# VectorE finishes the gathered rows alone; GLU and C products stay in PSUM; the affine row and the sigmoid move to ScalarE

## The diff under test

VectorE keeps the two GLU products and the C product with its sum in PSUM instead of in SBUF, so the bank is handed back after the last of them. The third GLU quad is taken ahead of the end of the convolution rows, and the loops over quads and C blocks are unrolled. The affine row of the layer norm and its sigmoid become sixteen activations on ScalarE, with scale and bias per channel. The output products no longer wait for the last C block as a whole: their second half waits for its high and low parts. In the tail VectorE multiplies row, root and norm weights in one operation; GpSimd's product and ScalarE's scaling go. The reload of the residual waits for the convolution rows instead of the last C block.

```diff
--- before.py
+++ after.py
@@ -194,7 +194,7 @@
         FIRST = {
             "pe": ("down_done",),
             "act": ("glub_out", "down_act"),
-            "dve": ("glua_out", "glu_m", "co_out0", "co_out1", "wo_out0", "wo_out1",
+            "dve": ("glua_out", "co_out0", "co_out1", "wo_out0", "wo_out1",
                     "down_dve"),
         }
 
@@ -361,7 +361,7 @@
             load(0, f[0], cols(wo, 0, 256), 256)
             load(1, f[1], cols(wo, 256, 256), 256)
 
-            sp.wait_ge(sem("co_out1"), 1 + 2)
+            sp.wait_ge(sem("yb_done"), 1)
             sp.dma_start(at(HT, KD * N), xt_dram).then_inc(sem("xt_keep"), 16)
             with sp.Fori(0, 3) as i:
                 load(0, i + (f[0] + 1), cols(wo, i * 512 + 512, 256), 256)
@@ -402,10 +402,10 @@
             for j in range(NT):
                 sp.wait_ge(sem("y_done"), j + 1)
                 if j < 2:
-                    sp.dma_start(o_["y_prompt"][0, j * TOK:(j + 1) * TOK, :], o[:, j, 0, :]).then_inc(sem("out_sp"), 16)
+                    sp.dma_start(o_["y_prompt"][0, j * TOK:(j + 1) * TOK, :], o[:, j, 1, :]).then_inc(sem("out_sp"), 16)
                 else:
-                    sp.dma_start(o_["y_prompt"][0, 192:256, :], o[0:64, j, 0, :]).then_inc(sem("out_sp"), 16)
-                    sp.dma_start(o_["y_sample"][0], o[64:96, j, 0, :]).then_inc(sem("out_sp"), 16)
+                    sp.dma_start(o_["y_prompt"][0, 192:256, :], o[0:64, j, 1, :]).then_inc(sem("out_sp"), 16)
+                    sp.dma_start(o_["y_sample"][0], o[64:96, j, 1, :]).then_inc(sem("out_sp"), 16)
             sp.wait_ge(sem("out_sp"), 64)
 
         @block.gpsimd
@@ -517,11 +517,6 @@
                         out=yg[:, j, r, :], out_offset=None, in_=slots_dram[:, :],
                         in_offset=bass.IndirectOffsetOnAxis(ap=idx[:, r, j:j + 1], axis=0),
                     ).then_inc(sem(f"rows_in{j}"), 16)
-
-            po.wait_ge(sem("back_in"), 32)
-            for j in range(NT):
-                po.wait_ge(sem("sum_done"), j + 1)
-                po.tensor_tensor(yg[:, j, 1, :], yg[:, j, 0, :], at(GF, D, rows=TOK), ALU.mult).then_inc(sem("gained"), 1)
 
         @block.tensor
         def _(pe):
@@ -560,7 +555,7 @@
 
             x_ready = [((sem("x_high"), 2), (sem("x_high"), 4)), ((sem("x_low"), 2), (sem("x_low"), 4))]
             u_ready = [[(sem(n), half + 1) for half in range(2)] for n in ("u_high", "u_low")]
-            m_ready = [[(sem(n), half + 1) for half in range(2)] for n in ("m_high", "m_low")]
+            m_ready = [[(sem("m_high"), half + 1) for half in range(2)], [(sem("co_out1"), 1 + half + 1) for half in range(2)]]
 
             pe.wait_ge(sem("consts"), 5)
             nat = at(XNAT, NT, KD, P, rows=TOK)
@@ -749,7 +744,6 @@
                     split_products(w_high, 1 + t, i * 2 + (CO_AT + t), KC, 512, y_high, y_low, [pb[:, 4 * t + c, 0:N] for c in range(4)])
 
             pe.wait_ge(sem("co_out0"), 1 + 2)
-            pe.wait_ge(sem("co_out1"), 1 + 2)
             with pe.Fori(0, 4) as i:
                 for t in range(2):
                     pe.wait_ge(sem(f"wo_out{t}"), 1 + i)
@@ -1127,7 +1121,7 @@
 
             def glu_gates(q):
                 act.wait_ge(sem("block_done2"), glu_fill[0] + q + 1)
-                act.wait_ge(sem("glu_m"), 1 + q)
+                act.wait_ge(sem("glua_out"), 1 + q)
                 act.activation(at(SBT2, 4, N), pb[:, 4:8, 0:N], ACT.Sigmoid).then_inc(sem("glub_out"), 1)
 
             high(w_high, 0, glu_fill[1], GLU_AT + 1)
@@ -1144,7 +1138,12 @@
             glu_gates(2)
             high(w_high, 2, glu_fill[0] + 3, GLU_AT + 6)
             act.wait_ge(sem("ln_rows"), 2)
-            act.activation(at(SQ, KC, CW), vp[:, :, 0:CW], ACT.Sigmoid).then_inc(sem("ln_act"), 1)
+            for func, out in ((ACT.Sigmoid, at(SQ, KC, CW)), (ACT.Identity, vp[:, :, 0:CW])):
+                if func == ACT.Identity:
+                    act.wait_ge(sem("ln_act"), 1 + KC)
+                for c in range(KC):
+                    act.activation(out[:, c, :], vp[:, c, 0:CW], func, scale=cv[:, c_lg + c:c_lg + c + 1],
+                                   bias=cv[:, c_lb + c:c_lb + c + 1]).then_inc(sem("ln_act"), 1)
             high(w_high, 0, glu_fill[1] + 3, GLU_AT + 7)
             glu_gates(3)
             with act.Fori(0, 2) as i:
@@ -1271,10 +1270,6 @@
                                accum_out=at(RT + 4 * j, 1, rows=TOK)).then_inc(sem("ss_done"), 1)
                 act.wait_ge(sem("var"), j + 3)
                 act.activation(at(RT + 4 * j + 1, 1, rows=TOK), at(RT + 4 * j, 1, rows=TOK), ACT.Sqrt).then_inc(sem("root"), 1)
-                act.wait_ge(sem("scale_done"), j + 1)
-                act.wait_ge(sem("gained"), j + 1)
-                act.activation(yg[:, j, 0, :], yg[:, j, 1, :], ACT.Copy, scale=at(RT + 4 * j + 1, 1, rows=TOK))\
-                    .then_inc(sem("y_done"), 1)
             act.wait_ge(sem("vout"), 32)
             act.wait_ge(sem("fin_dma"), 64)
 
@@ -1609,10 +1604,9 @@
             def glu_products(q):
                 dve.wait_ge(sem("block_done0"), glu_fill[1] + q + 1)
                 dve.wait_ge(sem("glub_out"), 1 + q + 1)
-                v.tensor_tensor(sb, pb[:, 0:4, 0:N], sb, ALU.mult).then_inc(sem("glua_out"), 1)
-                dve.wait_ge(sem("glua_out"), 1 + q + 1)
-                quad = bass.ds(q * 4, 4)
-                v.tensor_tensor(m_all[:, quad, :], sb, sg[:, quad, :], ALU.mult).then_inc(sem("glu_m"), 1)
+                quad = slice(4 * q, 4 * q + 4)
+                chain(v.tensor_tensor(pb[:, 0:4, 0:N], pb[:, 0:4, 0:N], sb, ALU.mult))
+                v.tensor_tensor(m_all[:, quad, :], pb[:, 0:4, 0:N], sg[:, quad, :], ALU.mult).then_inc(sem("glua_out"), 1)
 
             glu_products(0)
 
@@ -1635,40 +1629,32 @@
             chain(v.tensor_tensor(sd, sd, t3, ALU.mult))
             dve.wait_ge(sem("ln_act"), 1)
             chain(v.tensor_tensor(vp[:, :, 0:CW], vp[:, :, 0:CW], sd.unsqueeze(1).to_broadcast([P, KC, CW]), ALU.mult))
-            for c in range(KC):
-                chain(v.tensor_scalar(vp[:, c, 0:CW], vp[:, c, 0:CW], cv[:, c_lg + c:c_lg + c + 1],
-                                      cv[:, c_lb + c:c_lb + c + 1], ALU.mult, ALU.add))
             dve.sem_inc(sem("ln_rows"), 1)
-            dve.wait_ge(sem("ln_act"), 2)
+            glu_products(2)
+            dve.wait_ge(sem("ln_act"), 1 + 2 * KC)
             sq = at(SQ, KC, CW)
             yb = y_full[:, :].rearrange("p (k n) -> p k n", n=N)
             chain(v.tensor_tensor(yb[:, :, 0:TP], vp[:, :, 0:TP], sq[:, :, 0:TP], ALU.mult))
             chain(v.tensor_tensor(yb[:, :, TP:N], vp[:, :, SMP:CW], sq[:, :, SMP:CW], ALU.mult))
             chain(v.tensor_scalar(y_high[:, :], y_full[:, :], 1.0, None, ALU.mult))
             v.tensor_tensor(y_low[:, :], y_full[:, :], y_high[:, :], ALU.subtract).then_inc(sem("yb_done"), 1)
-            with dve.Fori(2, 4) as i:
-                glu_products(i)
-            dve.wait_ge(sem("glu_m"), 1 + 4)
-            with dve.Fori(0, 2) as i:
-                chain.enter(i, 4)
+            glu_products(3)
+            dve.wait_ge(sem("glua_out"), 1 + 4)
+            for i in range(2):
                 for t in range(2):
-                    q = bass.ds(i * 8 + 4 * t, 4)
+                    q = slice(i * 8 + 4 * t, i * 8 + 4 * t + 4)
                     mh, ml, mf = (x[:, :].rearrange("p (k n) -> p k n", n=N)[:, q, :] for x in (m_high, m_low, m_full))
-                    qb = bass.ds(i * 8 + 4 * t + KD, 4)
-                    dve.wait_ge(sem(f"block_done{1 + t}"), co_fill[t] + i + 1)
-                    v.tensor_tensor(sb, pb[:, 4 * t:4 * t + 4, 0:N], sg[:, qb, :], ALU.mult).then_inc(sem(f"co_out{t}"), 1)
-                    dve.wait_ge(sem(f"co_out{t}"), 1 + i + 1)
-                    chain(v.tensor_tensor(mf, mf, sb, ALU.add))
-                    ins = v.tensor_scalar(mh, mf, 1.0, None, ALU.mult)
+                    total = pb[:, 4 * t:4 * t + 4, 0:N]
+                    dve.wait_ge(sem(f"block_done{CO_PLAN[t]}"), co_fill[t] + i + 1)
+                    chain(v.tensor_tensor(total, total, sg[:, KD + i * 8 + 4 * t:KD + i * 8 + 4 * t + 4, :], ALU.mult))
+                    chain(v.tensor_tensor(total, total, mf, ALU.add))
+                    ins = v.tensor_scalar(mh, total, 1.0, None, ALU.mult)
                     if t == 0:
                         chain(ins)
-                        chain(v.tensor_tensor(ml, mf, mh, ALU.subtract))
                     else:
-
                         ins.then_inc(sem("m_high"), 1)
                         dve.wait_ge(sem("m_high"), i + 1)
-                        v.tensor_tensor(ml, mf, mh, ALU.subtract).then_inc(sem("m_low"), 1)
-            chain.leave(2)
+                    v.tensor_tensor(ml, total, mh, ALU.subtract).then_inc(sem(f"co_out{t}"), 1)
 
             sums = at(SUMS, 2, N)
             chain(v.memset(sums, 0.0))
@@ -1861,7 +1847,10 @@
```

(5 more changed lines are left out.)

## What the kernel has to compute

```python
xn   = rmsnorm(x, norm_mix_g)
u_ssm, v_a, v_b, g_a, g_b = split(xn @ w_in)
y_s, new_re, new_im = s5_scan(u_ssm, ...)
gl   = gelu(y_s) @ w_ssm_glu                       # "GLU"
y_a  = gl[..., :D] * sigmoid(gl[..., D:])
v    = v_a * sigmoid(v_b)
y_b  = silu(layernorm(depthwise_conv31(v), ln_g, ln_b)) @ w_conv_out   # "C product"
m    = sigmoid(g_a) * y_a + sigmoid(g_b) * y_b
h    = x + m @ w_out                               # "output product"
h    = h + hier_moe(rmsnorm(h, norm_ffn_g), ...)   # 32 experts, two per token
y    = rmsnorm(h, norm_final_g)
```

## Baseline

| | |
|---|---|
| time, median of 3 | 1444.01 us (1440.1 to 1448.59) |
| profiled execution | 1441.66 us, its span 1440.0 us |
| mean granted TensorE clock | 0.948 |
| busy: PE, DVE, ACT, POOL | 1273.6, 614.4, 380.4, 526.6 us |
| DMA | 363.34 MB, mean 252 GB/s |
| chain that ended last | PE 63%, DMA 18%, DVE 6%, ACT 2%, issue 2% |

### One profiled run, no edit

The page is one execution under the profiler, slowest core; times in us unless marked ns, Lnnn a source line. Parts: engine busy times, 40 slices in busy tenths (PEclk is TensorE's granted clock), DMA queues, the critical chain, the costliest instruction groups (busy, mean ns, idle before and its releaser), DMA issues.

```text
span 1440.0 us, 23546 instructions
## 1 busy us (share of the span) xinstructions
PE 1273.6 (88%) x9906; PEld 1164.2 (81%) x9906; DVE 614.4 (43%) x1061; ACT 380.4 (26%) x446; POOL 526.6 (37%) x167
## 2 busy tenths in 40 slices
PE   5898776999999899898998789999999999999920
PEld 4898776999999899898998487878778788788820
DVE  5992630688887624738123731111111111111136
ACT  5433232333233533322232511111111111111113
POOL 1657255556566567658575400000000000000013
PEclk9999998999999999999999889999999999999965
DMA  9878487454575333616456206999999999999973
GB/s 276 226 229 231 142 292 250 148 201 170 189 241 190 109 117 117 234 59 209 149 175 233 66 0 250 406 412 426 411 403 411 411 423 413 413 410 413 306 232 97
DMA packets 149524, 363.34 MB, mean 252 GB/s; under 512 B 30437, under 2 KB 119069, under 8 KB 133495
## 3 DMA queue, kind: packets, MB, share of 16 engines
q1 hardware_dynamic: 130061, 339.76, 63.7%
q10 hardware_dynamic: 18730, 18.01, 3.9%
q0 software_dynamic: 672, 4.72, 1.3%
HBM read 332.66 MB, written 29.80 MB: 252 GB/s over the span
## 4 chain that ended last, share of the span: by engine, by line
PE 63%; DMA 18%; DVE 6%; ACT 2%; issue 2%; ACTq 1%; SPq 1%; POOL 1%; DVEq 0%
PE pb L533 62%; DMA weights<-in_w_exp_up 8%; DMA arena<-in_w_exp_up 5%; DMA weights<-in_w_in 2%; DMA tab_keep<-arena 1%; DMA u_keep<-arena 1%; DMA arena<-slot_rows,arena 1%; ACTq L1002 1%; DMA arena<-tab_keep 1%; ACT w_high L947 1%; PE pb L922 1%; DVE arena L1861 1%; DVE arena L1869 1%; ACT arena L1020 0%; DVE y_full L1645 0%
## 5 line engine op out<-in xcount | busy, mean ns | idle before, releaser
L437 POOL TENSOR_TENSOR w_low<-weights,w_high 128x2048 fp32r<-128x2048 f32 x96 | 451.0, 4709 | 319.7 <-ACT w_high L947 289.6
L533 PE MATMUL pb<-arena 128*64 128x256 f32 (+7 forms) x2722 | 324.5, 328 | 41.8 <-ACT arena L1020 15.3
L533 PEld LDWEIGHTS pb<-arena 128*128 128x128 f32 (+5 forms) x2722 | 265.4, 171 | 97.1 <-issue 34.7
L947 ACT ACTIVATE w_high<-weights 128x2048 fp32r<-128x2048 f32 x96 | 183.3, 1918 | 423.7 <-PE pb L533 264.0
L485 POOL COPY arena<-arena 128x1024 f32 x31 | 32.5, 1049 | 479.1 <-PE pb L533 479.1
L533 PE MATMUL pb<-x_high,w_high 128*128 128x288 f32 x896 | 136.4, 307 | 17.3 <-ACT w_high L947 8.1
L533 PEld LDWEIGHTS pb<-x_high,w_high 128*128 128x128 f32 x896 | 127.5, 198 | 18.8 <-issue 11.1
L533 PE MATMUL pb<-x_low,w_high 128*128 128x288 f32 x896 | 130.0, 298 | 0.0
L533 PE MATMUL pb<-x_high,w_low 128*128 128x288 f32 x896 | 128.3, 296 | 0.7 <-POOL w_low L437 0.7
L533 PEld LDWEIGHTS pb<-x_low,w_high 128*128 128x128 f32 x896 | 124.1, 191 | 0.0
L533 PEld LDWEIGHTS pb<-x_high,w_low 128*128 128x128 f32 x896 | 122.1, 188 | 1.2 <-POOL w_low L437 1.2
(11 more groups left out here) (283 smaller groups left out, 1401.2 us busy)
## 6 DMA issues: line engine op xcount, KB each, us to landing
weights<-in_w_in SPq DMA_DIRECT2D x28, 2048.0 KB, 9.9
weights<-in_w_exp_gate SPq DMA_DIRECT2D x16, 2048.0 KB, 13.6
weights<-in_w_exp_up SPq DMA_DIRECT2D x16, 2048.0 KB, 17.9
weights<-in_w_exp_down SPq DMA_DIRECT2D x16, 2048.0 KB, 9.3
arena<-in_w_exp_gate SPq DMA_DIRECT2D x16, 2048.0 KB, 13.7
arena<-in_w_exp_up SPq DMA_DIRECT2D x16, 2048.0 KB, 18.1
arena<-in_w_exp_down SPq DMA_DIRECT2D x16, 2048.0 KB, 9.6
weights<-in_w_ssm_glu SPq DMA_DIRECT2D x8, 2048.0 KB, 8.0
```

The lines of the kernel that those rows point to most:

```text
L437: po.tensor_tensor(w_low[:, o:o + 2048], weights[:, o:o + 2048], wh[:, half * 2048:(half + 1) * 2048], ALU.subtract)\
L533: return pe.matmul(out, lhsT, rhs, start=first, stop=last)
L947: act.activation(wh[:, half * 2048:(half + 1) * 2048], weights[:, s * SLOT + half * 2048:s * SLOT + (half + 1) * 2048], ACT.Copy)\
```

## Timing with the edit

New time over old: 0.9893, so faster.

The kernel after takes 1427.1 us (median of 5 runs, 1425.85 to 1431.58) against 1444.01 us before (median of 5, 1440.1 to 1448.59): ratio 0.9893, 95% interval 0.9864 to 0.9921, so 11.4 to 19.6 us less. The profiled execution took 1426.93 us, its span 1425.2 us.

A forecast was written before the change was run, and what follows sets the result against it. The prediction took TensorE, stopped only where VectorE holds back banks or operands, to bound the product stretch, and a VectorE chain the tail. About 13 us plus 9 us, less perhaps 1, gained gave 1422 us, range 1414 to 1432.

The forecast's parts named there:

- the tail: From about 1404 us, a VectorE chain: forecast to end near 1425.5 instead of 1434.5 us, 9 us gained, less perhaps 1.
- the product stretch: About 480 to 790 us, bound by TensorE: changes at its three stops were forecast to gain about 13 us.
- The stop before the last GLU block: First TensorE stop in the product stretch, 6.02 us: forecast to vanish, gaining 6.0 plus about 1.8 of slow matmuls.
- The stop before the output products: Third TensorE stop in the product stretch, 4.21 us: forecast to vanish, gaining 4.2 plus about 2.4 us.
- The rival: C blocks: GpSimd slows products writing PSUM to 5 us each, costing 28 us, time about 1460 us; slower given 0.02.
- The stop before the C products: Second TensorE stop in the product stretch, 1.88 us: forecast to grow by one product, 1.4 us.
- ScalarE's extra work: In the product stretch: about 5 us more for ScalarE, before a weight block whose load lands later anyway.
- Carried through the experts: Expert stage: the stretch's gain of about 13 us was forecast to carry through, as expert loads start by TensorE's progress.

## Afterwards

### Why the prediction was right, and where it was off

The forecast was 1422 us, 22 us less, made of 13 us in the product stretch and 9 us in the tail. Measured: 1427.1 us, 16.9 us less, inside the range of 1414 to 1432 us and in the direction forecast.

**The gain has two causes, in two places that add up.** By the measured times the main one is in the tail: VectorE no longer works beside GpSimd's products there, and its chain went from 30.0 to 20.3 us. With the tail's lines alone the kernel took 1436.12 us against 1443.44 (ratio 0.9927, 6.8 to 14.4 us less). The other is in the product stretch: VectorE takes the third GLU quad before it finishes the convolution rows, and TensorE's stop of 6 us before the last GLU block is gone. With the stretch's lines alone the kernel took 1438.76 us (0.9963, 2.9 to 7.7 us less). The products in PSUM without that order measured no gain (1445.2 us, 0.9995). The two ratios multiply to 0.9890; the whole change measured 0.9893, 11.4 to 19.6 us less.

**The tail, forecast 9 us: right.** The chain from the second tile's sum to the last finished row went from 30.0 to 20.3 us. In the kernel before, the first sum of the second tile took 5.37 us instead of 2.35, beside GpSimd's product of the first tile, which ran from 1403.24 to 1407.73 us; a one-column product of VectorE took 4.06 us instead of 0.15, beside GpSimd's next product. From the timeline of the kernel before:

```profile
1403.24 4.49 POOL L524 TENSOR_TENSOR arena<-arena 96x2048 f32<-96x2048 f32 x1 [7.95 <-DVE arena L1871]
...
1412.34 4.49 POOL L524 TENSOR_TENSOR arena<-arena 96x2048 f32<-96x2048 f32 x1 [4.61 <-DVE arena L1871]
...
1412.79 4.06 DVE L1861 TENSOR_TENSOR arena<-arena 96x1 f32<-96x1 f32 x1
```

In the kernel after, where GpSimd has no work there, the sum takes 2.35 us and the one-column product 0.15:

```profile
1404.80 0.15 DVE L1847 TENSOR_TENSOR arena<-arena 96x1 f32<-96x1 f32 x1
```

The page "SBUF — State Buffer" of the Trainium skill, section "Who interferes with whom", says that a VectorE instruction with two SBUF inputs contends with a GpSimd instruction that reads SBUF. The section "Summary: rules for kernel authors" of that page of the Trainium skill says that the second of the two to issue then waits until the first finishes. The trace agrees: the one-column product, ready at 1412.79, ended at 1416.85, about when GpSimd's product (1412.34, 4.49 us) did.

**The stop before the last GLU block, forecast to vanish: right, and shown to come from the order.** Two kernels with the products in PSUM and the affine row on VectorE differ, ahead of the tail, only in the place of the third GLU quad. In its old place, behind the convolution rows, the stop was 7.31 us and the stretch 344.7 us; taken first, the stop was gone and the stretch 334.3 us (one trace each). The forecast also gave credit to taking the affine row off VectorE; that was not needed. No run takes the quad first with the products still in SBUF, so how much of this needs PSUM is not shown; nor is what the earlier reload of the residual is worth, which is in every kernel with PSUM products.

**The stop before the output products, forecast to vanish: right.** Dropping only TensorE's wait for the last C block, with the products still in SBUF, did not do it: TensorE stopped for 5.79 us in the middle of the first output block instead of 4.21 us ahead of it, and the time did not change (1447.49 us, ratio 1.0013). With the operands in PSUM the four operations on a C block took 1.36 us each and fitted under the first half of the output block. The section "Who interferes with whom" of the page "SBUF — State Buffer" of the Trainium skill says that a VectorE instruction with at most one SBUF input, outside its two-port modes, does not contend with GpSimd; the trace agrees, with 16 of 16 such operations at about 1.36 us, all begun while GpSimd was busy. The rival, that operations writing PSUM are slowed too and the kernel gets to 1460 us, falls with the same number.

**The stop before the C products, forecast to grow by one product, 1.4 us: mis-sized.** It grew by 4.0 us, from 1.88 to 5.89. The forecast put ScalarE's extra work at about 5 us and took it for free, as it stood ahead of a weight block that landed later. The sixteen activations took 8.94 us where the one sigmoid takes 2.32, so 6.6 us more, and the convolution rows waited for them. The rows' last four operations started at 596.0 us, ran into GpSimd's next weight differences, and took 19.6 us instead of 15.2; VectorE came to the last GLU quad at 615.6 us. First and last of the four in the kernel before:

```profile
590.05 6.57 DVE L1645 TENSOR_TENSOR y_full<-arena 128x2048 f32<-128x2048 f32 x1 [8.11 <-ACT arena L1147]
...
598.51 6.79 DVE L1648 TENSOR_TENSOR y_low<-y_full,y_high 128x2304 fp32r<-128x2304 f32 x1
```

The sixteen activations of the kernel after:

```profile
587.05 8.94 ACT L1145 ACTIVATE arena<-arena 128x318 f32<-128x318 f32 x16
```

The chain of waits of the kernel after, 590 to 625 us (start, duration, what):

```profile
592.09 3.91 ACT arena L1145 x7
...
596.02 2.30 DVE y_full L1637
...
598.35 4.74 DVE y_full L1638
...
603.12 5.66 DVE y_high L1639
...
608.80 6.86 DVE y_low L1640
615.65 3.06 issue
618.71 6.38 PE pb L528 x31
```

With the affine row back on VectorE the rows' four operations started at 593.8 us, took 14.8 us, and the stop was 3.19 us. So the stretch gave 10.1 us in the trace (347.5 to 337.4), where the sum had 13; without the activations per channel on ScalarE it gave 13.2. Taken apart by these traces: 2.9 us from the products in PSUM, 10.4 from the order, 3.1 lost again to the activations.

**Carried through the experts, forecast in full: not shown.** By the traces stretch and tail make 19.8 us; the time gained 16.9. The new stretch with the old tail gained 2.9 to 7.7 us, less than its 10.1 in the trace; the products in PSUM alone gained nothing measurable of their 2.9. The lengths of the stretch are not the doubt: the four traces that have it as before lie between 347.5 and 348.7 us. But the first two groups of expert products ran slowly (8.81 and 9.45 us instead of 7.13 and 7.76) in all four traces with products in PSUM; of the four with the old stretch, one had neither group slow, one the first, and two both. The experts took 491.6 to 497.5 us behind the old stretch and 495.6 to 499.1 us behind the new. So a few us of the stretch's gain may be lost there, but eight traces don't settle whether the change causes it or the executions differ by chance.

### What to carry to other kernels

Where VectorE and GpSimd work side by side, look in the trace for the same VectorE operation at two very different durations, and ask what waits for it. Giving the whole job to one engine paid in the tail. PSUM operands made the slow operations short and even, but alone they left 2.9 us in the trace and no measured gain, as the GLU banks were held one product longer; what paid in the stretch was to take the job that TensorE waited for ahead of a longer one. A wait that is loosened lets other engines start earlier as well: see whether what they start holds up the operation that is waited for. Work moved to an idle engine is free only if nothing that the critical engine needs waits behind it.

### What the runs showed of the hardware that was not expected

TensorE's granted clock fell for a few us at the start of the experts in seven of the eight traces, though TensorE had stopped for only 1.9 us after work at a granted clock of 1.00. Windows over the first 64 products and the next 11 us, first in the first trace of before, then in the kernel after (busy us and count by engine, then granted clock, DMA share, GB/s): the clock was 1.00 and 1.00, and 0.81 and 0.85. Of the two levels, 2.4 GHz is 1.00 and 1.2 GHz is 0.50; the window from 870 to 872 us in the kernel after shows 0.50. The first 64 products took 1.7 us more for it.

```profile
878.60:885.70 7.10, 7.10 (x64) 5.35 (x64) 0.83 (x2) 2.08 (x3) 0.00 (x0) 1.00 0.92 383
885.70:897.00 11.30, 9.74 (x87) 7.08 (x87) 2.72 (x6) 1.89 (x5) 2.09 (x2) 1.00 1.00 426
```

```profile
867.80:876.60 8.80, 8.77 (x64) 6.46 (x64) 0.83 (x2) 2.08 (x3) 0.00 (x0) 0.81 0.94 387
876.60:888.00 11.40, 9.84 (x74) 6.28 (x72) 1.78 (x4) 1.81 (x5) 1.21 (x2) 0.85 1.01 433
...
870.00:872.00 2.00, 2.00 (x13) 1.39 (x11) 0.00 (x0) 0.00 (x0) 0.00 (x0) 0.50 1.05 442
```

Two traces of one unchanged kernel differed by 7.3 us in span, 5.3 us of it in the experts. Between two single traces a difference of that size is no finding.
